# A chunked RWKV-7 scan: triangular inverses built from 32x32 blocks, with both scan directions in one set of products and operations

## The chip, the core and the metric

The kernel runs on one core of one Trainium2 chip. The metric is the device time of the whole program in microseconds (us), from one launch. Five engines are named below: PE is the matrix engine (TensorE), PEld its weight loads, DVE is VectorE, ACT is ScalarE, SP issues the weight stream. Products land in PSUM, whose eight banks of 128 partitions x 512 words are named by `K.PS[rows, bank, columns]`.

## The reference, cut to what matters

The program is three transformer blocks, one after the other, on 512 tokens of width 1024. The change touches one stage of the third block: the recurrence of an RWKV-7 mixer with 8 heads of 64, which is run forwards and backwards (2 directions) over 528 tokens (16 meta tokens and 512 others).

```python
def rwkv7_step(S, inp):
    r, w, k, v, kk, kka = inp
    sa = jnp.einsum('dbhij,dbhj->dbhi', S, -kk)
    S = S * w[..., None, :] + sa[..., :, None] * kka[..., None, :] + v[..., :, None] * k[..., None, :]
    y = jnp.einsum('dbhij,dbhj->dbhi', S, r)
    return S, y

def rwkv7_mixer(p, ...):
    ...
    S0 = jnp.zeros((N_DIR, B, RWKV_HEADS, HEAD_DIM, HEAD_DIM), jnp.float32)
    _, ys = lax.scan(rwkv7_step, S0, xs)
    ys = ys.transpose(1, 2, 0, 3, 4)
    y = ys[0] + jnp.flip(ys[1], axis=1)
    ...
```

## The kernel before

The program is a list of stages that share the engines; each stage has a part for PE, ACT and DVE. Most of it is large products of weights in two fp32r halves (lines 334 to 336, 449 to 451). The stage of the change is `RwkvScan`, lines 2246 to 2541. It runs once, and everything in it is written out, without a loop in the program: each of its instructions stands in the instruction stream once.

The scan is done in chunks. The meta tokens are chunk -1, in one direction; chunks 0 to 7 have 64 tokens each, in two directions `d`. The eight heads are four pairs `q`; a pair lies in the two halves of the 128 partitions. Inside a chunk, the dependence of a token on the earlier ones of its chunk is a 64x64 triangular system for each head and direction, so 16 systems in a chunk. Its matrix I + N has N = strictly triangular products of `a` and `b` rows. The kernel computes the inverse by doubling: starting from the inverses of the 2x2 diagonal blocks, each level joins blocks of size b to blocks of size 2b.

`steps` (line 2269) gives the order: the inverse of chunk c+1 is prepared while chunk c is solved. What PE issues for one such step, in this order, is:

- `fill(("N", "ab"))`, line 2347: the products for N and its transpose, into banks 6 and 7; then for chunk c `right_side` (lines 2357, 2363, 2367) and `early_sums` (2375, 2377).
- `below` and `doubled` for the first level, with `solution` (2382) and `late_sums` (2389, 2391) of chunk c between them.
- Three more levels, with the fills of `rb`/`ak`, `rk` (2347) and of the transposed rows `b_rows`/`k_rows`, `v_rows` (2344) between them; then a fifth level that gives only one of the two results.

A level is two round trips between PE and DVE. `below` (line 2402) multiplies N by the inverse so far, per direction: 8 products of 64x64 into bank `d`. DVE masks the result to the blocks of this level and writes `c_y` (2478). `doubled` (2409 and 2412) multiplies from both sides, again 8 products each and direction, since both the inverse P and its transpose are kept in `c_p`. DVE adds both to `c_p` (2485, 2487); the last level writes `c_pf` (2487) and skips the transpose. While DVE works on one direction, PE may work on the other.

```python
            for d in range(self.dirs(n)):
                P.e.wait_ge(P.sem("inverse_ready"), P.due("inverse_ready"))
                for F, t, q, at in one_way(n, d):
                    last = mm(K.PS[t, d, at:at + 64], K.c_n[t, d, q, :], K.c_p[t, 0, d, q, :], start=True, stop=True)
```

In the code, `mm` is one product of two fp32 operands. In the trace, it is two MATMUL and two LDWEIGHTS records. In this text a pair is one MATMUL record with its LDWEIGHTS record, so a product is two pairs. Tile shapes such as 64*64 are the rows and columns of the PE array that a pair uses: F and t choose the upper or lower half of the partitions for operands and result.

ACT copies right sides, solutions and transposed rows out of PSUM (2287) and half of the outputs (2313). DVE begins a chunk with three masked copies (2458) and adds the unit matrix (2471); later it masks `c_rb`, `c_ak`, `c_rk` (2458), and updates the state `c_s` (2495, 2499). One weight panel is split in this stage for the products after it (161 on ACT, 171 on DVE). After the scan comes `OutputAndQueries`, which starts with products of `ys` (line 2686).

## Time and profile before

| what | value |
|---|---|
| three runs, median (lowest to highest) | 3638.68 us (3636.92 to 3640.56) |
| the profiled execution, own time | 3639.07 us |
| its span, first to last instruction | 3637.3 us |
| PE busy / DVE busy / ACT busy | 3478.2 / 1954.3 / 1253.4 us |
| mean granted clock of PE | 0.983 |
| the scan, first grams to the last sums | 2797.6 to 3046.6 us |

The profile gives, for one profiled execution, the busy time of each engine, the chain of waits, groups of instructions by line, and the instructions in order of time. In rows of a timeline the columns are the start in us, the length in us, the engine, the line, the operation, output<-inputs, the tile and the shape, the count, and in brackets the idle time of the engine before it with what ended it. "issue" there is idle time with no wait that the profile shows.

### The profile page before, as it was taken

The page shows a single profiled execution, that of the slowest core. Times are in us where ns is not written, and L with a number is a line of the kernel's source. Part 1 is how long each engine was busy: PE and PEld are TensorE (multiplying, and loading weights), DVE is VectorE, ACT ScalarE, POOL GpSimd, SP SyncE. Part 2 cuts the span into 40 slices and gives each one's busy share as a digit, 9 for nine tenths or more (in the row PEclk, how much of TensorE's full clock was granted, in tenths as well). Part 3 has the DMA queues.
Part 4 walks back from the last instruction along what each step waited for, and adds up shares of the span by engine and source line. Part 5 has one row for each costly group of instructions (what it writes and reads, how often), then busy time and mean ns, then how long its engine had stood idle before and what let it go on. Part 6 is the DMA issues. An engine that isn't in the chain of part 4 may idle for free.

```text
span 3637.3 us, 56212 instructions
## 1 busy us (share of the span) xinstructions
PE 3478.2 (96%) x23343; PEld 2871.5 (79%) x23343; DVE 1954.3 (54%) x2685; ACT 1253.4 (34%) x1598; POOL 0.2 (0%) x4
## 2 busy tenths in 40 slices
PE   9999999998999999999999989999999887999998
PEld 7778888887788877778887768887887875888887
DVE  4565736436574653565344355344676666845434
ACT  3474424324342441443223343223532113333222
POOL 0000000000000000000000000000000000000000
PEclk9999999999999999999999999999999999999999
DMA  4102232221123222113222212222233002022231
GB/s 155 58 1 93 93 103 93 93 98 42 58 93 104 93 95 98 41 58 104 93 99 98 81 58 93 93 96 101 91 108 137 4 5 91 5 81 93 93 104 70
DMA packets 50432, 297.10 MB, mean 82 GB/s; under 512 B 6848, under 2 KB 7872, under 8 KB 17349
## 3 DMA queue, kind: packets, MB, share of 16 engines
q1 hardware_dynamic: 39376, 269.92, 21.9%
q10 hardware_dynamic: 10868, 24.41, 1.8%
q8 instruction: 150, 2.46, 0.3%
q14 instruction: 38, 0.30, 0.0%
HBM read 283.99 MB, written 10.33 MB: 81 GB/s over the span
## 4 chain that ended last, share of the span: by engine, by line
PE 90%; DVE 7%; ACT 2%; issue 1%; DMA 0%; DVEq 0%; ACTq 0%; PEldq 0%
PE PS L334 13%; PE PS L336 13%; PE PS L335 13%; PE PS L449 8%; PE PS L450 7%; PE PS L451 7%; PE PS L1902 2%; PE PS L1903 2%; PE PS L1904 2%; PE PS L2409 1%; PE PS L1219 1%; PE PS L2826 1%; PE PS L2412 1%; PE PS L1199 1%; PE PS L215 1%
## 5 line engine op out<-in xcount | busy, mean ns | idle before, releaser
L171 DVE TENSOR_TENSOR WL<-W,WH 128x2048 fp32r<-128x2048 f32 x254 | 582.1, 2292 | 729.3 <-ACT WH L161 723.6
L161 ACT ACTIVATE WH<-W 128x2048 fp32r<-128x2048 f32 x254 | 485.8, 1912 | 1105.2 <-PE PS L451 578.0
L334 PE MATMUL PS<-XH,WH 128*128 128x512 f32 x2144 | 837.8, 391 | 4.3 <-issue 4.3
L335 PE MATMUL PS<-XL,WH 128*128 128x512 f32 x2144 | 835.1, 390 | 0.0
L336 PE MATMUL PS<-XH,WL 128*128 128x512 f32 x2144 | 835.0, 389 | 0.0
L334 PEld LDWEIGHTS PS<-XH,WH 128*128 128x128 f32 x2144 | 403.1, 188 | 93.7 <-issue 10.6
L335 PEld LDWEIGHTS PS<-XL,WH 128*128 128x128 f32 x2144 | 403.1, 188 | 84.5 <-issue 1.0
L336 PEld LDWEIGHTS PS<-XH,WL 128*128 128x128 f32 x2144 | 403.0, 188 | 84.0
L689 DVE TENSOR_TENSOR PS<-PS,R 128x512 f32<-128x512 f32 x248 | 170.9, 696 | 442.4 <-PE PS L336 439.8
L449 PE MATMUL PS<-HH,WH 128*128 128x512 f32 (+1 forms) x960 | 374.7, 390 | 1.2
L451 PE MATMUL PS<-HH,WL 128*128 128x512 f32 (+1 forms) x960 | 373.6, 389 | 0.0
L450 PE MATMUL PS<-HL,WH 128*128 128x512 f32 (+1 forms) x960 | 373.5, 389 | 0.0
L449 PEld LDWEIGHTS PS<-HH,WH 128*128 128x128 f32 x960 | 180.2, 188 | 42.9 <-issue 5.8
L451 PEld LDWEIGHTS PS<-HH,WL 128*128 128x128 f32 x960 | 180.2, 188 | 37.6
L450 PEld LDWEIGHTS PS<-HL,WH 128*128 128x128 f32 x960 | 180.2, 188 | 37.0
L952 ACT ACTIVATE CV<-PS,params 128x512 f32<-128x512 f32 x88 | 67.9, 779 | 228.4 <-DVE PS L689 228.4
L1902 PE MATMUL PS<-XHM,WH 128*128 128x264 f32 (+1 forms) x416 | 139.4, 335 | 6.1 <-DVE slots L2100 6.1
L1903 PE MATMUL PS<-XLM,WH 128*128 128x264 f32 (+1 forms) x416 | 137.7, 331 | 0.0
L1904 PE MATMUL PS<-XHM,WL 128*128 128x264 f32 (+1 forms) x416 | 137.4, 330 | 0.0
L449 PE MATMUL PS<-XH,WH 128*128 128x512 f32 x256 | 103.7, 405 | 15.0 <-DVEq L100 15.0
L450 PE MATMUL PS<-XL,WH 128*128 128x512 f32 x256 | 102.5, 401 | 0.0
L451 PE MATMUL PS<-XH,WL 128*128 128x512 f32 x256 | 102.4, 400 | 0.0
(480 smaller groups left out, 4607.9 us busy)
## 6 DMA issues: line engine op xcount, KB each, us to landing
W<-in_weights SPq DMA_DIRECT2D x254, 1024.0 KB, 4.9
gate_spill<-slots ACTq DMA_DIRECT2D x16, 256.0 KB, 2.1
gates<-gate_spill ACTq DMA_DIRECT2D x2, 2048.0 KB
x_spill<-X ACTq DMA_DIRECT2D x1, 2048.0 KB, 8.0
X<-x_spill ACTq DMA_DIRECT2D x1, 2048.0 KB
out<-X ACTq DMA_DIRECT2D x8, 256.0 KB, 2.1
W<-in_weights SPq DMA_DIRECT2D x2, 512.0 KB, 5.0
X<-in_x ACTq DMA_DIRECT2D x4, 256.0 KB, 7.2
```

What stands on the lines that cost most here:

```text
L161: P.e.activation(K.WH[:, s, :], K.W[:, s, :], ACT.Copy).then_inc(P.sem("hi_ready"), P.adds("hi_ready"))
L171: P.e.tensor_tensor(K.WL[:, s, :], K.W[:, s, :], K.WH[:, s, :].bitcast(F32), ALU.subtract).then_inc(P.sem("weights_split"), P.adds("weight ...
L334: P.e.matmul(out, wh[:, k, c], xh[:, k, r], start=(k == 0), stop=False)
L335: P.e.matmul(out, wh[:, k, c], xl[:, k, r], start=False, stop=False)
L336: last = P.e.matmul(out, wl[:, k, c], xh[:, k, r], start=False, stop=(k == KT - 1))
L449: P.e.matmul(out, K.WH[:, s, c], h, start=(first and kk == 0), stop=False)
L450: P.e.matmul(out, K.WH[:, s, c], l, start=False, stop=False)
L451: last = P.e.matmul(out, K.WL[:, s, c], h, start=False, stop=(last_panel and kk == 1))
L689: P.e.tensor_tensor(ps, ps, K.RB[:, :], ALU.mult).then_inc(P.sem("tile_scaled"), P.adds("tile_scaled"))
L1902: P.e.matmul(out, wh[:, k, c], K.XHM[:, k, r], start=(k == 0), stop=False)
L1903: P.e.matmul(out, wh[:, k, c], K.XLM[:, k, r], start=False, stop=False)
L1904: last = P.e.matmul(out, wl[:, k, c], K.XHM[:, k, r], start=False, stop=(k == KT - 1))
```

## The change

The diagonal 32x32 blocks of each matrix are inverted by four levels instead of the first four levels of the 64x64 matrix, and the block across is made at the end (`joined`).

- `grams` takes the place of `fill(("N", "ab"))`: it makes only the 32x32 blocks that are needed. For each head and direction these are two diagonal blocks for N and two for its transpose, and one block across.
- `below` and `doubled` work on 32x32 blocks, four for each q and direction over the 128 partitions, on the PE tiles of rows 32j and columns 32j. Both directions come in one run of products behind one wait, and DVE handles both directions in one operation of 128x256 elements: one for `below`, two for `doubled`.
- `doubled` has no `final` form any more: it always makes both results.
- `joined` makes the block across by two products for each head and direction and writes it into `c_pf` with four copies of 32 partitions (line 2541 of the changed kernel). ACT copies the diagonal blocks into `c_pf` and signals `diagonal_ready`; `solution` and the next chunk's `begin` wait for it.
- The zero parts of `c_pf` are set once. The masks shrink from 1024 to 544 columns.

```diff
+    def across(self, d):
+
+        return [(64 * t + 32 * (1 - d), 64 * t + 32 * d) for t in range(2)]
+
+    def small(self, K, bank, at, n):
+
+        return K.PS[:, bank:bank + n, at:at + 128].rearrange("p d (q n) -> p d q n", q=4)
...
+                P.e.wait_ge(P.sem("inverse_ready"), P.due("inverse_ready", 5 if n >= 0 else 4))
+                for j, rows in enumerate(self.BLOCKS32):
+                    last = P.e.activation(K.c_pf[rows, 0:m, :, 32 * (j % 2):32 * (j % 2) + 32], K.b_p[rows, 0, 0:m, :, :], ACT.Copy)
+                last.then_inc(P.sem("diagonal_ready"), P.adds("diagonal_ready"))
...
+        def grams(c, freed):
+
+            for name in freed:
+                P.e.wait_ge(P.sem(name), P.due(name))
+            for kind, at in (("ab", 0), ("ba", 256)):
+                for d, F, t, q, cols in each(c):
+                    left, right = (src(c, d, x, F, q) for x in kind)
+                    for j in range(2):
+                        b = slice(32 * j, 32 * j + 32)
+                        last = mm(K.PS[t.start + 32 * j:t.start + 32 * j + 32, 6 + d, at + 32 * q:at + 32 * q + 32], left[:, b], right[:, b], start=True, stop=True)
+            if c >= 0:
+                for d, F, t, q, cols in each(c):
+                    a, b = 1 - d, d
+                    last = mm(K.PS[t.start + 32 * a:t.start + 32 * a + 32, 6 + d, 128 + 32 * q:160 + 32 * q],
+                              src(c, d, "a", F, q)[:, 32 * a:32 * a + 32], src(c, d, "b", F, q)[:, 32 * b:32 * b + 32], start=True, stop=True)
+            last.then_inc(P.sem("grams_done"), P.adds("grams_done"))
...
+            P.e.wait_ge(P.sem("diagonal_ready"), P.due("diagonal_ready"))
...
-        def one_way(n, d):
-            return [(F, t, q, 64 * q) for q in range(4) for e, F, t in self.quads(n) if e == d]
+        def every(n):
+            return [(d, q, rows) for q in range(4) for d in range(self.dirs(n)) for rows in self.BLOCKS32]
 
         def below(n):
 
-            for d in range(self.dirs(n)):
-                P.e.wait_ge(P.sem("inverse_ready"), P.due("inverse_ready"))
-                for F, t, q, at in one_way(n, d):
-                    last = mm(K.PS[t, d, at:at + 64], K.c_n[t, d, q, :], K.c_p[t, 0, d, q, :], start=True, stop=True)
-                last.then_inc(P.sem("below_done"), P.adds("below_done"))
-
-        def doubled(n, final=False):
-            for d in range(self.dirs(n)):
-                P.e.wait_ge(P.sem("below_ready"), P.due("below_ready"))
-                for F, t, q, at in one_way(n, d):
-                    last = mm(K.PS[t, d, at:at + 64], K.c_p[t, 1, d, q, :], K.c_y[t, d, q, :], start=True, stop=True)
-                if not final:
-                    for F, t, q, at in one_way(n, d):
-                        last = mm(K.PS[t, d, 256 + at:320 + at], K.c_y[t, d, q, :], K.c_p[t, 1, d, q, :], start=True, stop=True)
-                last.then_inc(P.sem("inverse_done"), P.adds("inverse_done"))
+            P.e.wait_ge(P.sem("inverse_ready"), P.due("inverse_ready"))
+            for d, q, rows in every(n):
+                last = mm(K.PS[rows, d, 32 * q:32 * q + 32], K.b_n[rows, d, q, :], K.b_p[rows, 0, d, q, :], start=True, stop=True)
+            last.then_inc(P.sem("below_done"), P.adds("below_done"))
+
+        def doubled(n):
+
+            P.e.wait_ge(P.sem("below_ready"), P.due("below_ready"))
+            for d, q, rows in every(n):
+                last = mm(K.PS[rows, d, 32 * q:32 * q + 32], K.b_p[rows, 1, d, q, :], K.b_y[rows, d, q, :], start=True, stop=True)
+            for d, q, rows in every(n):
+                last = mm(K.PS[rows, d, 128 + 32 * q:160 + 32 * q], K.b_y[rows, d, q, :], K.b_p[rows, 1, d, q, :], start=True, stop=True)
+            last.then_inc(P.sem("inverse_done"), P.adds("inverse_done"))
...
+        def joined():
+
+            across = [(d, q, a, b) for q in range(4) for d in range(2) for a, b in self.across(d)]
+            P.e.wait_ge(P.sem("inverse_ready"), P.due("inverse_ready"))
+            for d, q, a, b in across:
+                last = mm(K.PS[b:b + 32, d, 32 * q:32 * q + 32], K.b_across[a:a + 32, d, q, :], K.b_p[a:a + 32, 0, d, q, :], start=True, stop=True)
+            last.then_inc(P.sem("below_done"), P.adds("below_done"))
+            P.e.wait_ge(P.sem("below_ready"), P.due("below_ready"))
+            for d, q, a, b in across:
+                last = mm(K.PS[b:b + 32, d, 32 * q:32 * q + 32], K.b_p[b:b + 32, 1, d, q, :], K.b_y[b:b + 32, d, q, :], start=True, stop=True)
+            last.then_inc(P.sem("inverse_done"), P.adds("inverse_done"))
...
                 doubled(n)
-                below(n)
-                doubled(n, True)
-                P.e.wait_ge(P.sem("inverse_ready"), P.due("inverse_ready", 2))
+                joined()
+                P.e.wait_ge(P.sem("inverse_ready"), P.due("inverse_ready"))
...
-        def begin(n):
+        def in_blocks(dst, src, mask, n):
+            view = mask.rearrange("p d (a n) -> p d a n", a=1).broadcast_to([128, n, 4, 32])
+            return e.tensor_tensor(dst[:, 0:n, :, :], src, view, ALU.mult)
+
+        def begin(n, full):
 
             P.e.wait_ge(P.sem("grams_done"), P.due("grams_done"))
-            masked(K.c_p[:, 1], self.two(K, 6, 0, n), K.c_first[:, 0:n, :], n)
-            masked(K.c_p[:, 0], self.two(K, 6, 1, n), K.c_first[:, 1:1 + n, :], n)
-            masked(K.c_n, self.two(K, 6, 0, n), K.c_strict[:, 0:n, :], n).then_inc(P.sem("grams_masked"), P.adds("grams_masked"))
+            if full:
+                P.e.wait_ge(P.sem("diagonal_ready"), P.due("diagonal_ready"))
+            in_blocks(K.b_p[:, 1], self.small(K, 6, 0, n), K.b_first[:, 0:n, :], n)
+            in_blocks(K.b_p[:, 0], self.small(K, 6, 256, n), K.b_first[:, 1:1 + n, :], n)
+            if full:
+                e.tensor_copy(K.b_across[:, :, :, :], self.small(K, 6, 128, 2))
+            in_blocks(K.b_n, self.small(K, 6, 0, n), K.b_strict[:, 0:n, :], n).then_inc(P.sem("grams_masked"), P.adds("grams_masked"))
             P.e.wait_ge(P.sem("grams_masked"), P.due("grams_masked", 0))
-            eye = K.c_eye[:, :].rearrange("p (a n) -> p a n", a=1).broadcast_to([128, 4, 64])
+            eye = K.b_eye[:, :].rearrange("p (a b n) -> p a b n", a=1, b=1).broadcast_to([128, 2, 4, 32])
             for d in range(n):
-                for j in range(2):
-                    m = K.c_p[:, j, d, :, :]
-                    last = e.tensor_tensor(m, m, eye, ALU.add)
-                last.then_inc(P.sem("inverse_ready"), P.adds("inverse_ready"))
+                m = K.b_p[:, :, d, :, :]
+                last = e.tensor_tensor(m, m, eye, ALU.add)
+            last.then_inc(P.sem("inverse_ready"), P.adds("inverse_ready"))
...
-            for d in range(n):
-                P.e.wait_ge(P.sem("below_done"), P.due("below_done"))
-                mask = K.c_level[:, level, d:d + 1, :].broadcast_to([128, 4, 64])
-                e.tensor_tensor(K.c_y[:, d, :, :], self.two(K, 0, 0, n)[:, d], mask, ALU.mult).then_inc(P.sem("below_ready"), P.adds("below_ready"))
-
-        def doubled(n, final=False):
-            dst = K.c_pf if final else K.c_p[:, 0]
-            for d in range(n):
-                P.e.wait_ge(P.sem("inverse_done"), P.due("inverse_done"))
-                if not final:
-                    e.tensor_tensor(K.c_p[:, 1, d, :, :], K.c_p[:, 1, d, :, :], self.two(K, 0, 1, n)[:, d], ALU.add).then_inc(P.sem("dve_order"), P.adds("dve_order"))
-                P.e.wait_ge(P.sem("inverse_ready"), P.due("inverse_ready", 0, less=d))
-                e.tensor_tensor(dst[:, d, :, :], K.c_p[:, 0, d, :, :], self.two(K, 0, 0, n)[:, d], ALU.add).then_inc(P.sem("inverse_ready"), P.adds("inverse_ready"))
-            if not final:
-                P.e.wait_ge(P.sem("dve_order"), P.due("dve_order", 0))
+            P.e.wait_ge(P.sem("below_done"), P.due("below_done"))
+            in_blocks(K.b_y, self.small(K, 0, 0, n), K.b_level[:, level, 0:n, :], n).then_inc(P.sem("below_ready"), P.adds("below_ready"))
+
+        def doubled(n):
+            P.e.wait_ge(P.sem("inverse_done"), P.due("inverse_done"))
+            P.e.wait_ge(P.sem("inverse_ready"), P.due("inverse_ready", 0))
+            for j in range(2):
+                m = K.b_p[:, j, 0:n, :, :]
+                last = e.tensor_tensor(m, m, self.small(K, 0, 128 * j, n), ALU.add)
+            last.then_inc(P.sem("inverse_ready"), P.adds("inverse_ready"))
+
+        def joined():
+            P.e.wait_ge(P.sem("below_done"), P.due("below_done"))
+            e.tensor_copy(K.b_y[:, :, :, :], self.small(K, 0, 0, 2)).then_inc(P.sem("below_ready"), P.adds("below_ready"))
+            P.e.wait_ge(P.sem("inverse_done"), P.due("inverse_done"))
+            for d in range(2):
+                for a, b in self.across(d):
+                    last = e.tensor_copy(K.c_pf[b:b + 32, d, :, 32 * (1 - d):32 * (1 - d) + 32],
+                                         K.PS[b:b + 32, d, 0:128].rearrange("p (q n) -> p q n", q=4))
+            last.then_inc(P.sem("inverse_ready"), P.adds("inverse_ready"))
 
...
+                e.memset(K.c_pf[:, :, :, :], 0.0)
...
-                below(m, 4)
-                doubled(m, True)
+                joined()
...
+    masks += [row > col, row < col] + [level(d, 1) for d in (1, 0, 1)] + [level(d, b) for b in (2, 4, 8, 16) for d in range(2)]
```

On PE, the order of one step moves in two places. The first is the beginning of a chunk: grams, then the work on the meta chunk, then the first level (`ar_129` and `ar_130` are the operands of the two directions, `c_ak` and `c_v` operands of the right side). Before, with "..." for 14 more rows in the pattern of the first two:

```order
L2347 MATMUL PS<-ar_129 64x64 x2
L2347 MATMUL PS<-ar_130 64x64 x2
...
L2357 MATMUL PS<-c_v,c_ak 64x64 x8
L2377 MATMUL PS<-c_v,c_kT 64x64 x8
L2402 MATMUL PS<-c_p,c_n 64x64 x16
L2382 MATMUL PS<-c_r,c_pf 64x64 x8
L2409 MATMUL PS<-c_y,c_p 64x64 x8
L2412 MATMUL PS<-c_p,c_y 64x64 x8
L2409 MATMUL PS<-c_y,c_p 64x64 x8
L2412 MATMUL PS<-c_p,c_y 64x64 x8
L2391 MATMUL PS<-c_u,c_bT 64x64 x8
```

And in the changed kernel:

```order
L2375 MATMUL PS<-ar_129 32x32 x4
L2375 MATMUL PS<-ar_130 32x32 x4
...
L2379 MATMUL PS<-ar_129 32x32 x2
L2379 MATMUL PS<-ar_130 32x32 x2
...
L2389 MATMUL PS<-c_v,c_ak 64x64 x8
L2409 MATMUL PS<-c_v,c_kT 64x64 x8
L2434 MATMUL PS<-b_p,b_n 32x32 x32
L2415 MATMUL PS<-c_r,c_pf 64x64 x8
L2441 MATMUL PS<-b_y,b_p 32x32 x32
L2443 MATMUL PS<-b_p,b_y 32x32 x32
L2424 MATMUL PS<-c_u,c_bT 64x64 x8
```

The rows count products. The level of 16 + 32 products of 64x64 has become one of 32 + 64 products of 32x32, without a break between the directions. Over the whole scan PE has 3984 products before and 6000 in the changed kernel.

The second place is DVE in the levels of one chunk. Before, two levels read:

```order
L2478 TENSOR_TENSOR c_y<-PS,masks 128x256 x2
L2485 TENSOR_TENSOR c_p<-c_p,PS 128x256
L2487 TENSOR_TENSOR c_p<-c_p,PS 128x256
L2485 TENSOR_TENSOR c_p<-c_p,PS 128x256
L2487 TENSOR_TENSOR c_p<-c_p,PS 128x256
L2478 TENSOR_TENSOR c_y<-PS,masks 128x256 x2
L2487 TENSOR_TENSOR c_pf<-c_p,PS 128x256 x2
```

and in the changed kernel a level and the join:

```order
L2504 TENSOR_TENSOR b_y<-PS,masks 128x256
L2532 TENSOR_TENSOR b_p<-b_p,PS 128x256 x2
L2537 COPY b_y<-PS 128x256
L2541 COPY c_pf<-PS 32x4x32 x4
```

DVE has three operations of 128x256 in a level where it had six.

## Rows read from the trace of the kernel before

**Rows 1.** The page: busy time of the engines, share of the span.
```profile
PE 3478.2 (96%) x23343; PEld 2871.5 (79%) x23343; DVE 1954.3 (54%) x2685; ACT 1253.4 (34%) x1598; POOL 0.2 (0%) x4
```

**Rows 2.** Busy time by window: the meta chunk, then the rest of the scan.
```profile
core 0: us, PE busy (x) PEld busy (x) DVE busy (x) ACT busy (x) POOL busy (x), PEclk, DMA share, GB/s
2797.00:2814.60 17.60, 10.92 (x224) 9.90 (x224) 8.06 (x16) 2.95 (x4) 0.00 (x0) 0.75 0.40 133
2814.60:3046.60 232.00, 199.15 (x7744) 188.07 (x7744) 141.89 (x333) 30.16 (x54) 0.00 (x0) 0.99 0.02 5
```

**Rows 3.** Waits in 2814.6 to 3046.6: us in total, times, longest.
```profile
PEld PS L2402 <- issue: 5.5, 5, 1.8
...
PEld PS L2347 <- issue: 4.0, 4, 1.3
...
PEld PS L2409 <- issue: 2.7, 5, 0.9
```

**Rows 4.** Weight loads of PE in order of time, 2957 to 2966 us.
```profile
2958.21 0.13 PEld L2367 LDWEIGHTS PS<-c_s,ar 64*64 64x64 f32 x1 [0.26 <-issue]
2958.21 0.59 PEld L2375 LDWEIGHTS PS<-c_rk,c_v 64*64 64x64 f32 x32
2958.67 0.60 PEld L2377 LDWEIGHTS PS<-c_v,c_kT 64*64 64x64 f32 x32
2959.14 1.02 PEld L2402 LDWEIGHTS PS<-c_p,c_n 64*64 64x64 f32 x32
2960.07 1.02 PEld L2382 LDWEIGHTS PS<-c_r,c_pf 64*64 64x64 f32 x31
2961.95 0.13 PEld L2382 LDWEIGHTS PS<-c_r,c_pf 64*64 64x64 f32 x1 [0.86 <-issue]
...
2965.70 0.13 PEld L2391 LDWEIGHTS PS<-c_u,c_bT 64*64 64x64 f32 x1 [0.81 <-issue]
```

**Rows 5.** DMA in 2797 to 3047 us: queue, packets, MB, share.
```profile
q8 instruction: 62, 1.02, 1.8%
```

**Rows 6.** DMA in 2958 to 2966 us, 40 slices of 0.2 us.
```profile
DMA  0000003000000000000000000400000000000000
...
q8 instruction: 2, 0.03, 1.9%
```

**Rows 7.** DMA in 2826 to 2838 us, 40 slices of 0.3 us.
```profile
DMA  0100000000001000000000001000000001020000
...
q8 instruction: 4, 0.07, 2.1%
```

**Rows 8.** Timeline of one level, 2947.8 to 2951.4 us.
```profile
2947.84 1.15 PEld L2402 LDWEIGHTS PS<-c_p,c_n 64*64 64x64 f32 x32
...
2948.65 0.95 DVE L2478 TENSOR_TENSOR c_y<-PS,masks 128x256 f32<-128x256 f32 x2 [0.26 <-PE PS L2402]
...
2949.13 0.68 PE L2409 MATMUL PS<-c_y,c_p 64*64 64x64 f32 x16
...
2950.43 0.42 DVE L2485 TENSOR_TENSOR c_p<-c_p,PS 128x256 f32<-128x256 f32 x1 [0.84 <-PE PS L2412]
...
2950.77 0.41 DVE L2487 TENSOR_TENSOR c_p<-c_p,PS 128x256 f32<-128x256 f32 x1
```

**Rows 9.** Timeline of the last level and the next chunk's grams, 2951 to 2955 us.
```profile
2951.24 0.54 PEld L2402 LDWEIGHTS PS<-c_p,c_n 64*64 64x64 f32 x16
...
2954.60 1.02 PEld L2347 LDWEIGHTS PS<-ar 64*64 64x64 f32 x64 [0.66 <-DVE c_pf L2487]
```

**Rows 10.** Meta chunk, one direction, in order of time, and one window.
```profile
2801.53 0.42 DVE L2478 TENSOR_TENSOR c_y<-PS,masks 128x256 f32<-128x256 f32 x1 [0.78 <-PE PS L2402]
...
2808.48 0.55 PEld L2412 LDWEIGHTS PS<-c_p,c_y 64*64 64x64 f32 x16
...
2812.93 0.98 PEld L2344 LDWEIGHTS PS<-square_consts,c_meta 64*64 64x64 f32 x16
...
2811.00:2814.60 3.60, 2.51 (x43) 2.13 (x40) 0.84 (x2) 0.85 (x3) 0.00 (x0) 0.50 0.17 71
```

37 lines of the change are left out of this document (21 added, 16 removed).

## The prediction

> **What bounds the kernel now.** I read the page first: PE is busy for 96% of the span [rows 1], and most of that is large products which the change doesn't touch. So the question is what ends last inside the scan. The busy time by window shows it as 17.6 us for the meta chunk and 232.0 us for the other eight [rows 2]. PE is marked busy for 199 of the 232 us and DVE for 142, so neither is full. The number to look at in that row is another one: 7744 pairs of LDWEIGHTS and MATMUL in 232.0 us.
>
> The waits tell what fills the gaps. Among the largest waits of PE's weight loads are some that no instruction ends: "issue", 5.5, 4.0 and 2.7 us on three of the lines [rows 3]. In order of time they have a pattern [rows 4]. The load at 2958.21 us comes after such a gap, so does the one at 2961.95, and so does the one at 2965.70. Between the first two stand 1+32+32+32+31 = 128 pairs, and the time from gap's end to gap's end is 3.74 us, then 3.75. Each interval thus moves 128 pairs, that is 256 instructions, whatever they are.
>
> The DMA view names the source. In the 250 us of the scan the instruction queue q8 has 62 packets with 1.02 MB [rows 5]: 16.5 KB each, 64 bytes for each of 256 instructions. The program has 3984 products in the scan, so 7968 pairs, and 7968/128 = 62.3. The code of this stage is straight-line, so each packet is used once. In the 8 us around the gaps there are two packets, beginning in slices 6 and 25 of 0.2 us, at about 2959.3 and 2963.1 us [rows 6]. A packet begins about 1.1 us after PE has resumed, and PE resumes again 2.6 us after the packet began. That looks like one request at a time: a new block is asked for when the last one is entered. It gives a period of 3.7 us for 128 pairs, which no faster engine shortens. At present PE is near it: 232.0/60.5 blocks = 3.83 us a block.
>
> **The change, part by part.**
>
> *Products on PE.* A chunk had 32 products for the first grams and has 80. Four full levels had 48 each and have 96 each. The last had 32, the join has 32. Together 4*48 + 48 = 240 more for each of eight chunks, and 96 more for the meta chunk: 2016, as the order of the programs has it (3984 and 6000). In blocks: 2016*2/128 = 31.5 more.
>
> *Their running time, if instructions were there.* Where only two quadrants of the array are used, 32 loads take 1.02 us (2959.14), so (1.02-0.13)/31 = 28.7 ns a pair; where four are used, 0.59 us or 14.8 ns [rows 4]. So pairs on separate tiles overlap, and the tile is what repeats at some 58 ns for 64 columns. The new pairs have 32 columns and go round four tiles. The trace has no 32x32 tile, so I bound them: 14.8/2 = 7.4 ns if the tile's time halves with its columns, 28.7 ns if nothing is won. I take 7.4, since the tile's time is streaming.
>
> *A level.* Before, it takes 3.40 us from 2947.84 to 2951.24 [rows 8, 9], with PE on one direction while DVE has the other. Now the steps are in series: 192 pairs at 7.4 ns = 1.42; two drains of PE, each the 0.68 us of a group of 16 less its issue, 16*28.7 ns, so 0.22 each; DVE 0.42 for `below` and 0.75 for the two adds (2950.43 to 2951.18) [rows 8]; three handoffs of 0.05 us (DVE ends at 2801.53+0.42, PE begins at 2802.00 [rows 10]). That is 3.2 us. But 192 pairs are 1.5 blocks, and 1.5*3.71 = 5.6 us. The supply ends last, by far, so neither the halved DVE work nor the lost overlap of the directions shows.
>
> *Grams, join, copies.* The join is 64 pairs, five small DVE copies and two handoffs, some 2.1 us. The last level takes 3.36 us now (2951.24 to 2954.60 [rows 9]). Its half block is paid in the sum below. ACT's four new copies into `c_pf` run beside the join. Two things wait for them: DVE's first mask of the next chunk, which also waits for 80 products of grams, 1.25 blocks or 4.6 us later, and `solution`, 192 products or three blocks later, with `doubled` queued behind it on PE. I cost both at nothing; if ACT were late by one copy, it would be some 0.4 us a chunk, 3 us in all. The smaller mask load is nothing: it lands before the scan either way.
>
> *The sum.* The stretch after the meta chunk had 3872 products and has 5792, which are 90.5 blocks. For a block I take 3.71 us, a little under the two intervals seen (3.74, 3.75). It is 90.5*3.71 = 335.8 us, against 232.0: +103.8. The meta chunk has 3.25 blocks instead of 1.75, which is 12 us and fits under its waits for ACT's and DVE's split of a weight panel; I add 1 us. Against the profiled execution's 3639.1 us (its span is 3637.3, and the median of the runs is 3638.7, so there is nothing to correct) this is 3639.1 + 104.8 = **3744 us**.
>
> The block's period is the term that carries it. Its low end is where four packets follow closely: slices 1, 12, 24 and 35 of 0.3 us, 10.2 us for three intervals, 3.4 us each [rows 7]. By it 90.5*3.4 = 307.7, and the whole is 3716. Its high end is the present mean of 3.83: 346.6, and 3755.
>
> The Trainium skill bears on this in "Advanced Engine Details and Errata", section "ISA Cache": lines of 16 KB or 256 instructions, 32 KB in all but 128 KB on TensorE, and "Only 2 cache lines!". With two lines the sum is the one above; if TensorE held eight and had several requests open, it would be that of the first rival, 3605. The trace agrees with the 16 KB, and its gaps 128 pairs apart fit two lines, not eight.
>
> **The rivals.**
>
> 1. *The supply doesn't bind, and the shorter steps win: faster.* Then a level takes 3.2 instead of 3.4, the join 2.1 instead of 3.4, and the chunk's beginning an estimated 0.6 less by its shorter masks: (4*0.2 + 1.3 + 0.6)*8 = 22 us, and the issue waits of the three lines, 12 us [rows 3], go too: 3639 - 34 = **3605**. It decides where a block comes in under 232.0/90.5 = 2.56 us. For it speaks only that instructions are few bytes; against it, that no interval of the trace comes near 2.56.
> 2. *PE falls to its lower clock.* Rounds with 3.7 us for some 1.5 us of work leave PE mostly idle. In the meta chunk, with gaps between short groups, the granted clock falls to 0.50, 1.2 GHz, and 16 loads take 0.98 us instead of 0.55 [rows 10]; in the rest it is 0.99 [rows 2]. At 1.2 GHz the 192 pairs take 2.8 us and a level some 4.7, still under 5.6. The two-quadrant groups would suffer: 96 pairs a chunk at 57 ns, 5.5 us in place of 0.75 block or 2.8. At most 2.7*8 = 22 us more: **3766**.
> 3. *Small pairs are no quicker.* If each takes 28.7 ns, a level is 192*28.7 ns + 1.8 = 7.3 us and passes the supply: (7.3-5.6)*4*8 = 54 us more, **3798**. Rows 4 speak against it, as four quadrants already go at 14.8. The Trainium skill has such a floor, "TensorE: Matmul & The Clock Gate", section "Wait — 56ns, not 53.3ns?": starts never closer than about 25 ns, however small the product. By it a level would be 6.6 us and the whole 3776; the trace, with 14.8 ns over four quadrants, disagrees.
> 4. *The change does nothing to the time,* since grams and fills cover it. That needs the blocks to be reused, which straight-line code doesn't allow.
>
> **How the numbers follow.** The forecast has 0.72 (with block periods from 3.4 to 3.83), the lower clock 0.12, slow small pairs 0.09, a supply that doesn't bind 0.05, no effect 0.02. The range takes the low end of the block's period and the lower clock with some of the high end: **3714 to 3776**. Left out are the two faster or equal cases, the slow pairs and a little of each tail. About 0.2%, 7 us, is what a measurement of this kernel can tell from no change. Faster 0.05, within 0.02, slower 0.93.
>
> **What would show it.** In the changed profile, q8 should have 94 packets in the scan instead of 62, and the scan should last about 355 us. Issue waits should be the largest group on PE in it, at every 128 pairs, 3.7 us apart. The 32x32 pairs should come at 7 to 8 ns where they run. DVE's busy time should fall by some 20 us, and nothing after the scan should change. I am wrong if a level takes 3.2 us, if packets come closer than 3.4 us, or if a level takes over 6 us with no issue waits.

## The result

The changed kernel takes 3744.93 us (median of 4 runs, 3741.88 to 3749.18), the kernel before 3638.03 us on the same chips. The ratio is 1.0294, with a 95% interval of 1.0276 to 1.0311: 107 us slower. The forecast was 3744. The profiled execution shown below took 3743.5 us, its span is 3741.7.

The page of the changed kernel, busy time of the engines and then the instruction queue (before, the engines are [rows 1], and the queue had 150 packets):

```profile
PE 3498.7 (94%) x27375; PEld 2882.3 (77%) x27375; DVE 1907.9 (51%) x2590; ACT 1267.5 (34%) x1634; POOL 0.2 (0%) x4
...
q8 instruction: 182, 2.98, 0.3%
```

PE has 4032 more pairs and only 20.5 us more busy time. DVE works 46 us less. Neither tells of 107 us. The scan does, by window: the meta chunk, then the rest (before: [rows 2]).

```profile
core 0: us, PE busy (x) PEld busy (x) DVE busy (x) ACT busy (x) POOL busy (x), PEclk, DMA share, GB/s
2791.78:2808.12 16.34, 9.23 (x416) 8.08 (x417) 6.95 (x17) 3.06 (x5) 0.00 (x0) 0.67 0.39 133
2808.12:3152.78 344.66, 230.29 (x11584) 208.56 (x11584) 96.73 (x239) 44.38 (x90) 0.00 (x0) 0.66 0.02 6
```

The scan lasts 361.0 us, where it lasted 250.0 from its first grams to the first product of the next stage (2797.60 to 3047.56 us before): +111 us. It began 5.8 us earlier. The change alone doesn't make that: of the ten profiled kernels here whose scan is built like the one of before, four begin it at 2792 to 2794 us and six at 2797 to 2799. All four that are built like the changed one begin it at 2792 to 2793, so that the change favours the early start isn't excluded. Runs of one kernel differ by as much: in one series the kernel before took 3628.11 to 3640.49 us. From the scan's end to the end of the span it is 588.9 us, and it was 589.7.

In those 344.7 us PE is busy for 230 and DVE for 97. What ended PE's idle time stands in the waits of 2797 to 3160 us (line, what it waited for: us in total, times, longest; before: [rows 3]). L2434, L2441 and L2443 are the products of `below` and `doubled`:

```profile
PEld PS L2443 <- issue: 23.4, 16, 2.3
PEld PS L2441 <- DVE b_y L2504: 15.1, 18, 3.1
PEld PS L2441 <- issue: 14.5, 14, 2.1
PEld PS L2434 <- issue: 12.7, 12, 2.2
PEld PS L2375 <- DVE c_pf L2541: 10.1, 7, 1.4
PEld PS L2360 <- issue: 9.9, 7, 2.1
PEld PS L2362 <- issue: 9.4, 6, 2.1
```

These five issue rows come to 70 us, where the largest three came to 12. The timeline has them where they were expected (before: [rows 4, 8, 9]):

```profile
2955.57 0.18 PEld L2360 LDWEIGHTS PS<-square_consts,ar 64*64 64x64 f32 x1 [0.91 <-issue]
2955.86 0.94 PEld L2434 LDWEIGHTS PS<-b_p,b_n 32*32 32x32 f32 x64
2957.48 0.93 PEld L2441 LDWEIGHTS PS<-b_y,b_p 32*32 32x32 f32 x63 [0.68 <-DVE b_y L2504]
2959.31 0.12 PEld L2441 LDWEIGHTS PS<-b_y,b_p 32*32 32x32 f32 x1 [0.90 <-issue]
2959.31 0.97 PEld L2443 LDWEIGHTS PS<-b_p,b_y 32*32 32x32 f32 x64
2960.35 0.94 PEld L2360 LDWEIGHTS PS<-square_consts,rz_low 64*64 64x64 f32 x32
2961.41 0.51 PEld L2434 LDWEIGHTS PS<-b_p,b_n 32*32 32x32 f32 x31
2963.33 0.55 PEld L2434 LDWEIGHTS PS<-b_p,b_n 32*32 32x32 f32 x33 [1.41 <-issue]
2964.53 0.94 PEld L2441 LDWEIGHTS PS<-b_y,b_p 32*32 32x32 f32 x64 [0.65 <-DVE b_y L2504]
2965.36 0.54 PEld L2443 LDWEIGHTS PS<-b_p,b_y 32*32 32x32 f32 x31
2967.07 0.55 PEld L2443 LDWEIGHTS PS<-b_p,b_y 32*32 32x32 f32 x33 [1.18 <-issue]
2968.61 0.52 PEld L2451 LDWEIGHTS PS<-b_p,b_across 32*32 32x32 f32 x32 [0.98 <-DVE b_p L2532]
2969.80 0.52 PEld L2455 LDWEIGHTS PS<-b_y,b_p 32*32 32x32 f32 x32 [0.68 <-DVE b_y L2537]
2971.76 0.34 PEld L2375 LDWEIGHTS PS<-ar 64*32 64x32 f32 x33 [1.44 <-DVE c_pf L2541]
```

From the gap at 2955.57 to the next stand 1+64+63 = 128 pairs, then 1+64+32+31 = 128, then 33+64+31 = 128, and the intervals are 3.74, 4.02 and 3.74 us. One `below` now falls into two pieces of 31 and 33 loads with 1.41 us of nothing between them. In the 361.0 us of the scan q8 has 94 packets:

```profile
q8 instruction: 94, 1.54, 1.8%
```

So the picture of the prediction is there in these levels. But the clock is there too: 0.66 in the scan, where it was 0.99. That alone could be read as the cause, and so could the joint steps ("<-DVE b_y", 15.1 us). A profile doesn't tell these apart.

### The profile page after: what moved, and what is told of

Read it like the earlier page. It is cut to its first block, busy times and chain, and to the rows that moved or that the text cites. A ratio compares the mean times of both kernels' runs of the same rounds, so it can differ in the third digit from the quotient of the medians.

```text
span 3741.7 us, 64219 instructions
## 1 busy us (share of the span) xinstructions
PE 3498.7 (94%) x27375; PEld 2882.3 (77%) x27375; DVE 1907.9 (51%) x2590; ACT 1267.5 (34%) x1634; POOL 0.2 (0%) x4
## 4 chain that ended last, share of the span: by engine, by line
PE 88%; DVE 7%; issue 3%; ACT 1%; DMA 0%; DVEq 0%; ACTq 0%; PEldq 0%
PE PS L334 13%; PE PS L336 13%; PE PS L335 13%; PE PS L449 7%; PE PS L450 7%; PE PS L451 7%; PE PS L1902 2%; PE PS L1903 2%; PE PS L1904 2%; PE PS L1219 1%; PE PS L2441 1%; PE PS L2880 1%; PE PS L1199 1%; PE PS L2443 1%; PE PS L215 1%
```

## The experiments

The theory is that PE's instructions come in blocks of 64 products, one in some 3.7 us, and that the change added 31.5 blocks. Its rivals are that the joint steps cost the time, since one direction no longer works while the other waits, and that PE's lower clock does. The length of a scan below runs from its first grams to the first product of the next stage, in the profiled execution.

### Instructions that do nothing, in the kernel before

```diff
                 for F, t, q, at in one_way(n, d):
+                    for _ in range(4):
+                        P.e.nop(nofuse=True)
                     last = mm(K.PS[t, d, at:at + 64], K.c_n[t, d, q, :], K.c_p[t, 0, d, q, :], start=True, stop=True)
```

(and likewise in `doubled`)

> The kernel before, with four empty instructions on PE ahead of each product of below and doubled: 7424 more instructions in the scan, 29 blocks of 256, and not a product or an operation more. If the supply of instructions bounds the scan, it has 91.3 blocks; at 3.7 us a block it takes 338 us instead of 250, and the kernel some 3725 us, with gaps at the block's edges. If the loss of the change comes from small tiles or from the serial steps of a level, the empty instructions cost only what they take to pass: under 20 us in all.

Measured: 3651.29 us, ratio 1.0037 (1.0021 to 1.0053). The test failed as a test. In the 264 us of its scan the instruction queue has 63 packets, one more than before:

```profile
q8 instruction: 63, 1.03, 1.7%
```

Four for each of 1856 products would have been 29 more. So they weren't supplied as instructions of the size of the others, and the run says nothing on the supply. What the 14 us are, I did not find out; issue waits grew in it (12.1 us on the `below` line, 5.5 before).

### The changed kernel with half the products in its levels

```diff
-            return [(d, q, rows) for q in range(4) for d in range(self.dirs(n)) for rows in self.BLOCKS32]
+            return [(d, q, rows) for q in (0, 2) for d in range(self.dirs(n)) for rows in self.BLOCKS32]
...
-                last = mm(K.PS[rows, d, 32 * q:32 * q + 32], K.b_n[rows, d, q, :], K.b_p[rows, 0, d, q, :], start=True, stop=True)
+                last = mm(K.PS[rows, d, 32 * q:32 * q + 64], K.b_n[rows, d, q, :], K.b_p[rows, 0, d, q:q + 2, :], start=True, stop=True)
```

> The changed kernel, where each product of below and doubled takes the weights of q 0 or 2 for two q at once (64 columns in place of twice 32), so that the same columns pass through the same tiles, with 4392 products in place of 6000; the inverses are then not those of the reference. DVE and all waits stay. Supply: 68.6 blocks, some 3.8 us each, 261 us, the kernel near 3645 us. If the steps of a level in series, or the array's time, bound it: within 20 us of 3745.

Measured: 3652.07 us, ratio 1.0040 (1.0029 to 1.0051). Half of the weights are the wrong ones, so its inverses are not those of the reference; the columns, waits and DVE operations are the same. 93 us of the 107 are gone. Its scan takes 265.8 us with 4392 products, the changed one 361.0 with 6000: 95.2 us for 25.1 blocks, 3.79 us each. So the number of products makes the difference. A rival that only counts steps, or DVE's work, has none to offer here. The running time of the pairs themselves fell too (PE is busy for 178.0 us of 249 after the meta chunk, 230.3 of 344.7 in the changed kernel), so this run doesn't tell it from the supply. The bursts below do.

### The changed kernel with wide products in its waits

```diff
+        def wide():
+
+            mm(K.PS[:, 2, 0:256], K.ident[:, :], K.ones_row[:, 0:256], start=True, stop=True)
...
+            wide()
             doubled(n)
+            wide()
```

> The changed kernel with one more wide product (128x128 by 256 columns, 0.43 us of the array at the full clock) in each of eight waits of a chunk for DVE: 60 products, under one block of instructions, 26 us of array time at the full clock and 52 at half. Supply theory: the stalls take it up, 3745 within 15 us; if the low clock of the scan costs something and the wide products raise it, up to 15 us less. If PE's work and waits bound the scan: 25 us more or over.

Measured: 3745.10 us, ratio 1.0297 (1.0280 to 1.0314), no different from the changed kernel. The scan after its meta chunk, by window:

```profile
2809.00:3153.00 344.00, 249.74 (x11696) 205.16 (x11696) 95.95 (x237) 44.45 (x90) 0.00 (x0) 0.81 0.02 5
```

The edit puts seven such products into each of the eight chunks and four into the meta chunk. PE works 19 us more in it and the time doesn't move: it went into idle time. At the same time the granted clock is 0.81 instead of 0.66, and that brought nothing either. So the lower clock of the scan isn't what the 107 us are. What it does cost in one place is said further down.

### The kernel before with joint steps

```diff
-            for d in range(self.dirs(n)):
-                P.e.wait_ge(P.sem("inverse_ready"), P.due("inverse_ready"))
-                for F, t, q, at in one_way(n, d):
-                    last = mm(K.PS[t, d, at:at + 64], K.c_n[t, d, q, :], K.c_p[t, 0, d, q, :], start=True, stop=True)
-                last.then_inc(P.sem("below_done"), P.adds("below_done"))
+            P.e.wait_ge(P.sem("inverse_ready"), P.due("inverse_ready"))
+            for d, F, t, q, cols in each(n):
+                last = mm(K.PS[t, d, cols], K.c_n[t, d, q, :], K.c_p[t, 0, d, q, :], start=True, stop=True)
+            last.then_inc(P.sem("below_done"), P.adds("below_done"))
```

(and likewise in `doubled` and on DVE)

> One part of the change alone: both directions of a level in one run of products and in one DVE operation of 128x512, but in tiles of 64x64, so 3984 products as before. Supply theory: 62.3 blocks as before; the level alone gets longer, since nothing overlaps (products 0.92 + 1.84, drains 0.4, DVE 0.69 + 1.3, 5.2 us for 3.4), so above 3.71 us for its 0.75 block: slower by 10 to 50 us. If serial steps were the main loss of the change: near 3745.

Measured: 3683.48 us, ratio 1.0127 (1.0110 to 1.0144): 46 us against the kernel before, for the joint steps alone, at 64x64 tiles and the same 3984 products. Its largest waits are for DVE, not for issue:

```profile
PEld PS L2401 <- DVE c_p L2483: 24.4, 22, 1.5
PEld PS L2407 <- DVE c_y L2456: 22.5, 24, 0.9
```

So a joint step does cost time where the supply doesn't cover it: a level here is 0.75 block, some 2.8 us. That made a second reading of the 107 us possible, 46 of steps and 61 of the rest, and the next kernel asks for it.

### The changed kernel with its directions apart again

```diff
-            P.e.wait_ge(P.sem("inverse_ready"), P.due("inverse_ready"))
-            for d, q, rows in every(n):
-                last = mm(K.PS[rows, d, 32 * q:32 * q + 32], K.b_n[rows, d, q, :], K.b_p[rows, 0, d, q, :], start=True, stop=True)
-            last.then_inc(P.sem("below_done"), P.adds("below_done"))
+            for e in range(self.dirs(n)):
+                P.e.wait_ge(P.sem("inverse_ready"), P.due("inverse_ready"))
+                for d, q, rows in every(n):
+                    if d == e:
+                        last = mm(K.PS[rows, d, 32 * q:32 * q + 32], K.b_n[rows, d, q, :], K.b_p[rows, 0, d, q, :], start=True, stop=True)
+                last.then_inc(P.sem("below_done"), P.adds("below_done"))
```

> The changed kernel with its two directions apart again: half the products of a level, then the other half, each with its own wait and its own VectorE operation of half the width, as in the kernel before; 6000 products still. Theory 1 (supply): the 93.75 blocks stay, so it stays at 3730 to 3745 us. Theory 2 (the joint steps cost the time): the joint form cost 46 us when it was put into the kernel before, so some 3700 us here.

Measured: 3745.64 us (two runs, 3741.47 and 3749.80), ratio 1.0285 (1.0253 to 1.0317), the same as the changed kernel. The interval is 12 us to each side. What was 46 us at 0.75 block a level is nothing at 1.5 that these runs can tell. The waits for DVE's `b_y` fall back, and the issue waits rise in their place (waits of 2809 to 3151 us; the lines are those of `doubled`'s two products and of `below`):

```profile
PEld PS L2448 <- issue: 24.6, 16, 2.1
PEld PS L2445 <- issue: 19.1, 15, 2.1
PEld PS L2436 <- issue: 12.4, 12, 2.2
```

In the changed kernel the same three were 23.4, 14.5 and 12.7. The second reading, 46 + 61, falls: costs of the two kinds lie beside each other, they aren't added.

### A burst of tiny products in the kernel before, twice

```diff
+        def tiny(n, d, k, at0):
+
+            for i in range(k):
+                for F, t, q, at in one_way(n, d):
+                    r = slice(t.start, t.start + 32)
+                    mm(K.PS[r, d, at0 + at:at0 + at + 8], K.c_n[r, d, q, 0:32], K.c_n[r, d, q, 0:8], start=True, stop=True)
...
+                if n == 3 and d == 0 and not bursts:
+                    bursts.append(tiny(n, d, 160, 0))
```

> The kernel before with one burst of 1280 extra products put in once, in the first level of the inverse of a chunk in the middle of the scan: each takes a 32x32 corner of c_n as weights and 8 of its columns, writes 8 columns of the bank quadrant that the real product overwrites next, and waits for nothing. Nothing else is changed. Theory 1 (supply of PE instructions, one block of 64 products per 3.7 us): 20 blocks, +74 us, about 3711 us; in the trace 20 further packets of q8, 3.7 us apart, and a gap of PE after every 128 pairs. Theory 2 (PE's own rate for 32x32 pairs, 8.5 ns at full clock or 13 ns at half): 2560 pairs, +22 to +33 us, about 3659 to 3670 us, no gaps.

Measured: 3713.07 us, ratio 1.0196 (1.0166 to 1.0225), as the supply has it, with 81 packets in its scan instead of 62. But the timeline spoils it as evidence:

```profile
2945.78 3.49 PEld L2404 LDWEIGHTS PS<-c_n 32*32 32x32 f32 x128 [0.26 <-issue]
```

The 128 pairs go to two of the array's strips only and take 3.49 us, 27 ns each, of a period of 3.75. The rival's price of 8.5 to 13 ns was for pairs on four strips. Here PE itself needed nearly the whole time. The burst was repeated over all four:

```diff
-                    r = slice(t.start, t.start + 32)
+                    r = slice(t.start + 32 * (q % 2), t.start + 32 * (q % 2) + 32)
```

> The burst of 1280 tiny products again, their 32x32 weights now going round all four 32-row strips and not over two of them: in the first burst the trace shows 3.49 us of loads for 128 pairs, 27 ns a pair, so that PE itself needed nearly the block's 3.75 us and the run did not tell the two theories apart. Over four strips the changed kernel's trace has 8.5 ns a pair at full clock and 13 ns at half. Theory 1 (supply): the period stays at 3.7 us, of which PE now idles two thirds; 20 blocks, +74 us, 3706 to 3712 us. Theory 2 (PE's own rate): 2560 pairs, +22 to +33 us, 3655 to 3670 us.

Measured: 3711.46 us, ratio 1.0204 (1.0175 to 1.0234). The weight loads of PE in it, in order of time:

```profile
2944.78 1.80 PEld L2404 LDWEIGHTS PS<-c_n 32*32 32x32 f32 x128 [1.95 <-issue]
2948.80 1.80 PEld L2404 LDWEIGHTS PS<-c_n 32*32 32x32 f32 x128 [2.22 <-issue]
2952.55 1.79 PEld L2404 LDWEIGHTS PS<-c_n 32*32 32x32 f32 x128 [1.95 <-issue]
2956.02 1.79 PEld L2404 LDWEIGHTS PS<-c_n 32*32 32x32 f32 x128 [1.68 <-issue]
2959.49 1.80 PEld L2404 LDWEIGHTS PS<-c_n 32*32 32x32 f32 x128 [1.68 <-issue]
```

and the windows of the burst and the DMA queue in 2939 to 2974.5 us:

```profile
2941.00:2970.00 29.00, 15.13 (x1024) 14.36 (x1024) 0.00 (x0) 0.00 (x0) 0.00 (x0) 0.50 0.02 5
```

```profile
GB/s 0 0 0 18 0 0 0 0 18 0 0 0 18 0 0 0 18 0 0 0 18 0 0 0 18 0 0 0 18 0 0 0 18 0 0 0 18 0 0 0
...
q8 instruction: 9, 0.15, 1.6%
```

This is the disputed cost by itself. No other engine works, no product waits for anything, the pairs take half of the time that they took in the first burst, and the period is what it was: exactly 128 pairs, then nothing, every 3.47, 3.75 or 4.02 us, with one packet of 16 KB for each. Ten intervals, from the block that begins at 2937.02 to the one at 2973.65 us, are 36.63 us, 3.66 each. In them each packet begins 1.0 to 1.7 us after PE has resumed, and PE resumes again 2.3 to 2.7 us after the packet began. That is the order in which the prediction had it, one request at a time; that the request hangs on the entry into a block is read from this order, and no run varies it.

### A tiny product for every product of the levels, twice

```diff
             for d in range(self.dirs(n)):
                 P.e.wait_ge(P.sem("inverse_ready"), P.due("inverse_ready"))
+                tiny(n, d, 1, 0)
                 for F, t, q, at in one_way(n, d):
```

(and likewise ahead of both groups of `doubled`)

> The kernel before with one such tiny product (32x32 weights, 8 columns, no wait, overwritten by the real one) for every product of the levels: 1856 more, so 5840 in the scan, near the 6000 of the changed kernel, and every wait, VectorE operation and direction's turn as before. Theory 1 (supply): 29 blocks more at 3.7 us, +107 us, about 3744 us, as slow as the changed kernel. Theory 2 (the joint steps of the changed kernel, one direction waiting for the other, cost it its time): here only PE time is added, 3712 pairs at 8.5 ns, +32 us at most, under 3670 us.

Measured over two strips: 3760.05 us, ratio 1.0325 (1.0295 to 1.0355), 16 us above the expectation, which is put down to PE's own time for pairs on two strips and wasn't taken apart. Over four strips:

> The kernel before with a tiny product for every product of the levels (1856 more, 5840 in the scan), their 32x32 weights now going round all four strips, for the same reason: with two strips it took 3760 us, above the supply theory's 3744, since PE's own time came on top. Theory 1 (supply): 29 blocks more at 3.7 us, +107 us, 3735 to 3745 us. Theory 2 (joint steps, not supply): PE's own time only, 3712 pairs at 8.5 to 13 ns, +32 to +48 us, 3665 to 3685 us.

Measured: 3736.71 us (3730.37 and 3743.04), ratio 1.0274 (1.0231 to 1.0316). The scan by window, and its instruction queue in 2792 to 3140 us:

```profile
2815.00:3139.00 324.00, 284.35 (x11304) 255.26 (x11296) 143.88 (x335) 30.16 (x54) 0.00 (x0) 0.98 0.02 6
```

```profile
q8 instruction: 91, 1.49, 1.8%
```

This kernel has the waits, the order of directions and the DVE operations of before, its clock is 0.98, and it is 99 us slower, as the supply had it and far above the 48 us of the rival. Of the changed kernel it has only the number of instructions, nearly, and the intervals of the two overlap. Its scan of 347.2 us for 91.25 blocks gives 3.80 us a block with the meta chunk; the window shown has 3.67 us (324.00 us for 11304 pairs).

### Fewer products in the kernel before

```diff
-            return [(F, t, q, 64 * q) for q in range(4) for e, F, t in self.quads(n) if e == d]
+            return [(F, t, q, 64 * q) for q in (0, 2) for e, F, t in self.quads(n) if e == d]
...
-                    last = mm(K.PS[t, d, at:at + 64], K.c_n[t, d, q, :], K.c_p[t, 0, d, q, :], start=True, stop=True)
+                    last = mm(K.PS[t, d, at:at + 128], K.c_n[t, d, q, :], K.c_p[t, 0, d, q:q + 2, :], start=True, stop=True)
```

> The kernel before with two heads' products of a level taken as one of twice the columns (the right weights for the first of the two only, so the inverses are not the reference's): 928 products fewer (3056 in the scan, 47.75 blocks), the columns, waits and VectorE operations unchanged. Theory 1 (the kernel before is bound by supply too): up to 14.5 blocks less at 3.7 us, -54 us, 3584 us, or somewhat more (to 3605) where the turns of VectorE come out from under it. Theory 2 (before is bound by its chain of steps): 3630 us or more, since no step gets shorter.

Here too half of the weights of the levels are the wrong ones, and the inverses not those of the reference. Measured: 3614.71 us, ratio 0.9926 (0.9897 to 0.9954): 28 us less, between what the two theories gave. The largest waits of its scan (2815 to 3025 us):

```profile
PEld PS L2347 <- DVE c_ak L2458: 10.6, 8, 2.1
PEld PS L2409 <- DVE c_y L2478: 7.7, 24, 0.4
PEld PS L2402 <- DVE c_p L2487: 7.1, 24, 0.5
```

Only one wait of 1.0 us for issue is left on a level's lines. Its 47.75 blocks would be supplied in 181 us at 3.80, and the scan takes 227.8: here the steps end last. The kernel before, with 62.25 blocks or 237 us of supply and 250 us of scan, sits just where both limits nearly meet, so taking products away gives half of what adding them costs.

### Two versions with the same result and fewer products

`ab` and `rb` have the same left factor, `ak` and `rk` too. This version takes each two as one product of twice the columns:

```diff
+                    out = K.PS[t, 6 + d, :].rearrange("p (h n) -> p h n", h=2)[:, :, cols]
+                    last = mm(out, src(c, d, left, F, q), K.ar[d][F, 0:2, q, self.tokens(c, d)], start=True, stop=True)
...
-            fill(("rb", "ak") if full else ("ak",), n, ("grams_masked",))
             below(n)
-            if full:
-                fill(("rk",), n, ("grams_masked",))
+            P.e.wait_ge(P.sem("grams_masked"), P.due("grams_masked", 2 if full else 1))
+            shared(n, "k")
             doubled(n)
```

> The kernel before with fewer products for the same result: ab with rb, and ak with rk, share their left factor and are taken as one product of twice the columns (256 products fewer: 3728 in the scan, 58.25 blocks instead of 62.25), and VectorE masks them from the same bank. Theory 1 (supply): 4 blocks at 3.7 us, -15 us, 3622 us, up to 3632 us where the waits of VectorE come out from under the supply, as in the run with 928 products fewer, which gained 28 us and not 54. Theory 2 (before is bound by its steps alone): 3637 us or more, within 0.2%.

Measured, in five rounds: 3621.89 us against 3632.83, ratio 0.9971 (0.9961 to 0.9981). It is 11 us quicker than the kernel before, of the 15 that four blocks are worth. Its largest wait is new:

```profile
PEld PS L2366 <- DVE c_rb L2475: 14.3, 8, 2.3
```

PE stands before the products of `ak` until DVE has emptied the bank into `c_rb`. The last kernel moves those products behind the second level:

```diff
             below(n)
+            doubled(n)
             P.e.wait_ge(P.sem("grams_masked"), P.due("grams_masked", 2 if full else 1))
             shared(n, "k")
-            doubled(n)
-            fill(("b_rows", "k_rows"), n, ("grams_masked",))
             below(n)
+            fill(("b_rows", "k_rows"), n, ("grams_masked",))
             doubled(n, not full)
```

> The leaner version with its new wait moved: there PE waited 14.3 us in all, 8 times, for VectorE's mask into c_rb before it could take the products of ak and rk. Now these products stand one step later, behind the second level, and VectorE masks them after that level's adds. 3728 products still. If the supply (58.25 blocks at 3.7 us = 216 us) and the steps are what is left of the scan's 239 us, the wait gives back part of its 14 us: 3610 to 3618 us. If the supply alone bound it, moving a wait gives nothing: 3622 us, as measured for the leaner version.

Measured: 3636.30 us against 3637.12, ratio 1.0001 (0.9992 to 1.0011). Neither expectation held: by the medians all of the gain is lost. (Its profiled execution took 3630.98 us and keeps some in the scan, 246.4 us against 238.8 in the leaner version and 250.0 before.) The wait came back on other lines (2815 to 3046 us, then one place of it):

```profile
PEld PS L2427 <- DVE c_y L2495: 20.6, 24, 2.6
PEld PS L2344 <- DVE c_rk L2475: 5.3, 8, 0.7
```

```profile
2901.25 1.01 PEld L2420 LDWEIGHTS PS<-c_p,c_n 64*64 64x64 f32 x31
2904.20 0.54 PEld L2427 LDWEIGHTS PS<-c_y,c_p 64*64 64x64 f32 x16 [1.94 <-DVE c_y L2495]
```

The mask into `c_rb` still stands on DVE ahead of this level's own mask, and the updates of the state stand ahead of both. In the leaner version PE waited for the one and found the other done; now it waits for the other (L2427 was 4.0 us there). And the two masks of `ak` and `rk` are no longer beside the products of a level but between two levels. What each of these costs was not taken apart: moving the mask itself wasn't tried.

### The scans side by side

| kernel | products | blocks | scan, us | us a block |
|---|---|---|---|---|
| before | 3984 | 62.25 | 250.0 | 4.02 |
| changed | 6000 | 93.75 | 361.0 | 3.85 |
| changed, directions apart | 6000 | 93.75 | 359.3 | 3.83 |
| before, tiny products, four strips | 5840 | 91.25 | 347.2 | 3.80 |
| changed, wide products in the waits | 6060 | 94.69 | 362.1 | 3.82 |
| before, tiny products, two strips | 5840 | 91.25 | 369.4 | 4.05 |
| changed, half the level products | 4392 | 68.63 | 265.8 | 3.87 |
| before, fewer products in grams | 3728 | 58.25 | 238.8 | 4.10 |
| the same, `ak` and `rk` one level later | 3728 | 58.25 | 246.4 | 4.23 |
| before, half the level products | 3056 | 47.75 | 227.8 | 4.77 |
| before, joint steps | 3984 | 62.25 | 293.2 | 4.71 |

Blocks are products divided by 64, and the last column is the scan's length divided by them. The meta chunk is in it. It settles at 3.8 where the blocks are many, and rises where the steps end last, or where PE itself needs nearly the block's time (two strips).

## Why the prediction came out

**The bound.** That PE's instructions are supplied in blocks of 128 pairs, and that the scan's instructions are counted and not their size, was the step on which all rested. It is shown by the burst over four strips, which has nothing else in it, and by the kernel before with tiny products, which is as slow as the changed one. The Trainium skill's "Advanced Engine Details and Errata", section "ISA Cache", has the block of 16 KB and 256 instructions; the packets of the burst agree, one for each 128 pairs of two instructions.

**The sum.** 90.5 blocks at 3.71 us were to be 335.8 us and are 344.7, 3.81 a block: 9 us too little. Not all of this is the block's period, which is 3.66 us in the burst and 3.67 in the long scan with tiny products. Two places of the changed scan show what comes on top, by window: the end of a join with the next chunk's first grams, and the products that follow them.

```profile
2967.07:2971.95 4.88, 2.18 (x123) 1.77 (x130) 2.33 (x7) 1.66 (x4) 0.00 (x0) 0.50 0.01 3
2975.51:2980.69 5.18, 5.18 (x128) 5.12 (x129) 2.18 (x6) 0.36 (x1) 0.00 (x0) 0.50 0.01 3
```

Each is one block of 128 pairs (a window also counts what lies across its edges). The first took 4.88 us without an issue wait, with 3.10 us of waits for DVE in it (0.98, 0.68 and 1.44 in the rows shown with the result). The second took 5.18 us without any wait: PE was busy all the time, at its lower clock. From gap's end to gap's end, each with the block behind it, they take 8.41 us (2967.07 to 2975.48) and 8.50 (to 2983.98), together 2.1 us over four blocks of 3.71. So in this chunk the steps of the join, and then PE's own rate at 0.50, end last for a moment. In the next chunk the same two places take 7.59 and 7.72 us. How the 9 us divide over all chunks wasn't added up. Why an interval is 3.47 us, 3.75 or 4.02, nothing here shows; in the burst they stand side by side.

**The meta chunk** was to cost 1 us more. It took 16.3 us, and 17.0 before, counted from the first grams at 2797.60 (the window of 17.6 us in [rows 2] begins 0.6 us ahead of them). It had 12 us of supply under its waits, as forecast. That the whole was met to 1 us is in part luck: the scan with its meta chunk grew by 111.0 us and not by 104.8, and the 6.2 us too little stood against 5.8 us ahead of the scan and 0.8 behind it.

**A level** was to be 5.6 us by the supply. The fourth level of a chunk, which has no other products of PE in it, takes 4.9 to 7.2 us in the eight chunks and 6.15 in the mean (7.20 in the rows shown, 2961.41 to 2968.61), as the edges of the blocks fall. Together with the third, which has 32 more pairs in it, it takes 12.4 us in the mean for 416 pairs, 3.80 us a block. So the block sets the time, and a single level isn't a measure of it. The pairs of 32x32 tiles were to come at 7.4 ns. At full clock 63 loads take 0.63 us:

```profile
2984.24 0.63 PEld L2441 LDWEIGHTS PS<-b_y,b_p 32*32 32x32 f32 x63
2984.77 0.10 PEld L2443 LDWEIGHTS PS<-b_p,b_y 32*32 32x32 f32 x1
```

That is (0.63-0.10)/62 = 8.5 ns, with the 0.10 us of one load. At half clock it is (0.94-0.12)/63 = 13 ns. The rival that small pairs are no quicker is out. The Trainium skill's floor of about 25 ns between starts ("TensorE: Matmul & The Clock Gate", section "Wait — 56ns, not 53.3ns?") doesn't hold over four strips: the trace has a third of it.

**No supply bound**, the rival on the other side, is out by the same runs: in the kernel that needed only 47.75 blocks the steps end last, and in the levels of the changed one they are covered. So is **no effect**. **The lower clock** was a rival at 0.12 and +22 us. As a fact it occurred, 0.66 over the whole scan. Its price was too high: the kernel with wide products has 0.81 over the scan and gained nothing by it, and the one with tiny products has 0.98 and is as slow, since PE waits for instructions in either case. The 22 us were 8 chunks with 2.7 us each for groups over two quadrants. Such groups are in the block of 5.18 us above; with the block behind it, it is 1.1 us over two of 3.71, and 0.3 in the next chunk. So the price wasn't nothing, as the forecast had it, but well under the rival's.

**The joint steps** were taken as hidden under the supply, in the level at 3.2 us against 5.6. In the levels that is right, and now with a number: 46 us where there is little cover, none beyond the interval of 12 us where there is.

**The join** was to be 2.1 us and takes 3.15 (2968.61 to 2971.76). PE idles 1.44 us at its end until DVE's copies into `c_pf` are done. PE's wait for `c_pf` is 10.1 us in all. In the chunk shown it adds to the time, as the block of 4.88 us has no issue wait left that it could fill; in the next chunk the two blocks around the join take 3.80 us each, and it hardly does. It was sized too small by 1 us a chunk, and no run changes it alone.

**DVE's busy time** fell by 46 us and not by some 20. I had gone by its operations in the levels and left out that the masks at a chunk's beginning shrank as well. It decided nothing.

## What to carry to other kernels

Count PE's instructions before its columns. In straight code such as this, a product of fp32 is two pairs, 64 products are one block, and over many blocks neither these scans nor the burst came under 3.66 us a block, so a product is worth some 57 ns however small its tile. By that, splitting a product into smaller tiles is a loss wherever the pairs take less than the block's 29 ns each. Merging two with the same left factor gained 11 us in one order of the products and nothing in another, where the steps ended last. Where two costs lie beside each other, undo each alone: here one was worth 46 us in the one kernel and nothing in the other.

## What the runs showed that I had not expected

- The period of the instruction blocks doesn't depend on PE's clock: 3.66 us in the mean at 0.50 in the burst (3.47 to 4.02), 3.67 at 0.98 in the long scan with tiny products.
- Pairs of 32x32 tiles take 8.5 ns at full clock over four strips, and 27 ns over two strips at half clock.
- No-operation instructions ahead of PE's products didn't appear in the instruction queue's packets (63 against 62), but the kernel was 14 us slower.
- The granted clock is 0.50 in the burst, where PE idles half of the time, and 60 wide products in the scan's gaps bring it from 0.66 to 0.81 in the mean at no cost in time.
